# Gate projections of a hybrid encoder layer as Strassen groups of seven products, on eight cores

## The chip, the cores and the metric

The kernel runs on the 8 cores of one Trainium2 chip. Each core has TensorE (PE) for matmuls, VectorE (DVE), ScalarE (ACT), GpSimd (POOL) and SyncE (SP), working memory (SBUF) and eight accumulator banks (PSUM) of 128x512 f32. The metric is the device time of the slowest core in microseconds. The eight cores don't talk to each other: each has half of the tokens of one of four sequences.

## The reference

One encoder layer over (4, 4096, 1024). The parts that matter here:

```python
h = rmsnorm(x, norm1_g)
z = h @ w_in                       # NA q/k/v | Fourier input | memory q | 3 branch gates
gates = sigmoid(z[..., o0:] + b_gate).reshape(B, S, 3, D_MODEL)
y_na  = neighbourhood_attention_2d(qa, ka, va, na_rpb) @ w_na_o
y_f   = fourier_mix(f_u) @ w_f
y_mem = memory_cross_attention(qm, km, vm) @ w_mem_o
merged = gates[:, :, 0] * y_na + gates[:, :, 1] * y_f + gates[:, :, 2] * y_mem
x = x + merged @ w_out
h2 = rmsnorm(x, norm2_g)
x = x + square(relu(h2 @ w_ff1)) @ w_ff2
```

## The kernel before

Each core holds h for its 2048 own tokens as `HT` (8 chunks of 128 input features by the tokens, bf16), and the three branch inputs `oT`, `omT` and `Z` (4 chunks each). The program of each engine is written out by hand, in order, with semaphores between the engines. A sum on VectorE that waits holds up all that stands behind it on VectorE, and so for each engine.

The gate stage (`tensor_prog`, L894 to L908) loops over 8 output tiles `dc` of 128 features, 4 token blocks `tb` of 512 and 3 branches in the order `BR = (0, 2, 1)`, called pos 0, 1, 2. Each of these 96 rounds makes a gate product of 8 matmuls (128x128 weights, 128x512 tokens) into one bank and a branch product of 4 matmuls into the next; the eight banks are used in the ring `RING`. ScalarE takes the sigmoid of the gate bank into an f32 tile in SBUF (L1207), VectorE multiplies that tile by the branch bank (L1464), and for pos 1 and 2 adds two f32 tiles in SBUF (L1470); the last sum is written as bf16 into `mT`. GpSimd's queue carries the weight loads: one DMA per `dc` brings three gate tiles and two branch tiles (L554, cast from f32 to bf16).

Before the stage lies the column transform of the Fourier branch, whose tiles z 0 to 19 use the same ring of banks: L826 on TensorE, copied out by ScalarE and VectorE (L1283). ScalarE copies tiles 0 and 4 of every five, VectorE tiles 1, 2 and 3, three copies each. Still earlier the memory attention runs, in which GpSimd squares the queries (L479) and VectorE scales them (L1380, two inputs in SBUF).

After the stage comes the output projection (L935): 32 products of 8 matmuls over six banks, VectorE adds x (L1499), then the norm and the FFN. From its third step on the FFN's first matrix is already multiplied by Strassen's scheme (L944 `first_product`, `combine` at L1513 to L1528 on VectorE, the weight sums of `sum_weights` at L560 to L564 on GpSimd, `snapshot` on ScalarE), and its second matrix at L1015, added by VectorE at L1539.

Loads of x for the residual are issued by SyncE (L454): block 0 when the memory attention is done, blocks 1 to 3 after the last branch product. GpSimd issues the first FFN weights (L548, L549) when the column transform is done.

Of the kernel before, what the change touches and what calls it, by code (L numbers as in the profile page):

```python
# [155 lines left out]

def products_before(n):

    return 8 * n if n < 2 else 16 + 14 * (n - 2)
# [10 lines left out]
def build():  # L170
# [10 lines left out]
    wg_d = dram("w_gate", [8, 128, 4096], F32)  # L181
# [18 lines left out]
    with st:  # L200
# [71 lines left out]
        wg = [reg(R1_OFF + 4096 * i, 4096) for i in range(2)]  # L272
        gws = [b[:, 0:3072].rearrange("p (b k c) -> p b k c", b=3, k=8) for b in wg]
        wos = [b[:, 3072:4096].rearrange("p (b k c) -> p b k c", b=2, k=4) for b in wg]
# [4 lines left out]
        tmpf = [regf(R1_OFF + 20480 + 1024 * i, 512) for i in range(6)]  # L279
# [85 lines left out]
        d_wg, d_wout = [sem("d_wg%d" % i) for i in range(2)], sem("d_wout")  # L365
# [33 lines left out]
        def gate_banks(idx):  # L399
            return ps[RING[(2 * idx + 4) % 8]], ps[RING[(2 * idx + 5) % 8]]  # L400
# [10 lines left out]
        def sync_prog(e):  # L411
# [44 lines left out]
            e.wait_ge(v_mo, 16)  # L456
            load_x(0)
# [14 lines left out]
        def gpsimd_prog(e):  # L472
# [125 lines left out]

        def merged_mul(idx):
            return (idx // 3) * 5 + (1, 2, 4)[idx % 3]  # L600


        def tensor_prog(e):
# [277 lines left out]
            for dc in range(8):  # L881
                s = dc % 2
                e.wait_ge(d_wg[s], 16 * (dc // 2 + 1))
                for tb in range(4):
                    tsl = slice(tb * 512, (tb + 1) * 512)
                    for pos, br in enumerate(BR):
                        idx = (dc * 4 + tb) * 3 + pos
                        pg, py = gate_banks(idx)
                        if idx >= 4:
                            e.wait_ge(a_g, idx - 3)  # L890
                        else:
                            z_taken(e, 12 + 2 * idx)
                        for k in range(8):
                            ins = e.matmul(pg[:], lhsT=gws[s][:, br, k, :], rhs=h_rows(k, 8 * tb, 8), start=(k == 0), stop=(k == 7))  # L894
                        ins.then_inc(p_g, 1)
                        if idx >= 4:
                            e.wait_ge(v_m, merged_mul(idx - 4))
                        else:
                            z_taken(e, 13 + 2 * idx)
                        if idx == 2:  # L900
                            z_taken(e, 18)
                            z_taken(e, 19)
                        for k in range(4):
                            if br == 1:
                                ins = e.matmul(py[:], lhsT=Wf2[:, k, dc * 128:(dc + 1) * 128], rhs=Z[:, k, tsl], start=(k == 0), stop=(k == 3))  # L905
                            else:
                                att = oT if br == 0 else omT
                                ins = e.matmul(py[:], lhsT=wos[s][:, br // 2, k, :], rhs=att[:, k, tsl], start=(k == 0), stop=(k == 3))  # L908
# [838 lines left out]
```

## Time and profile before

| | us |
|---|---|
| median of 3 runs (lowest, highest) | 1096.21 (1094.86, 1096.88) |
| the profiled execution's own time | 1094.65 |
| its span, slowest core (all cores) | 1093.1 (1089.7 to 1093.1) |
| TensorE busy | 1050.9, 96% |
| VectorE, ScalarE, GpSimd busy | 688.1 (63%), 549.2 (50%), 165.0 (15%) |
| granted TensorE clock, mean over the span | 0.995 to 0.999 of full speed |

A time is that of the slowest core, from launch to end; the span is the part between its first and last instruction in the trace. Busy shares are means over stages that have different limits: what a change in one stage is worth has to be read from that stage.

### The profile page before, as it was taken

To read this page: it belongs to the slowest core of one execution; us is meant where nothing else is said; L and a number is where in the kernel's file an instruction comes from. 1 tells how busy PE (TensorE), PEld (TensorE's weight loads), DVE (VectorE), ACT (ScalarE), POOL (GpSimd) and SP (SyncE) were. 2 spreads that over 40 slices of the span, in tenths; PEclk is the share of its full clock that TensorE was granted. 3 is DMA by queue.
4 is the path that set the end of the run, shared out by engine and by line. 5 is a ranking of instruction groups with operands and counts; after the bars stand their busy time and mean duration, and the time that the engine had idled before them with its cause. 6 is when DMAs were issued, how large, how long until landed. Compare 5 with 4: busy or idle time off the path is not lost.

```text
span 1093.1 us, 18946 instructions; the slowest of 8 cores (1089.7 to 1093.1 us)
## 1 busy us (share of the span) xinstructions
PE 1050.9 (96%) x5586; PEld 512.0 (47%) x5586; DVE 688.1 (63%) x1182; ACT 549.2 (50%) x1007; POOL 165.0 (15%) x271
## 2 busy tenths in 40 slices
PE   3899999999998999999999999999999999999998
PEld 2345456666544444444444444444444444444443
DVE  3667866666666544444444466677777777677777
ACT  3588889999697322222222245433434444444440
POOL 0000154450230000000000000432131404040000
PEclk9899999999999999999999999999999999999999
DMA  8695643553393942210120650204041322222008
GB/s 264 211 224 191 181 78 73 100 102 74 67 204 79 189 76 39 39 34 11 34 39 1 179 129 1 39 1 78 1 78 19 60 39 40 40 40 39 1 13 296
DMA packets 28865, 92.96 MB, mean 85 GB/s; under 512 B 2656, under 2 KB 15072, under 8 KB 21984
## 3 DMA queue, kind: packets, MB, share of 16 engines
q0 software_dynamic: 7648, 40.90, 21.0%
q1 hardware_dynamic: 21120, 50.86, 15.4%
q8 instruction: 50, 0.82, 0.3%
q14 instruction: 47, 0.39, 0.1%
HBM read 117.96 MB, written 12.58 MB: 119 GB/s over the span
## 4 chain that ended last, share of the span: by engine, by line
PE 86%; ACT 6%; issue 4%; DVE 2%; DMA 1%; ACTq 0%; SPq 0%; DVEq 0%
PE ps L1015 20%; PE ps L944 15%; PE ps L894 15%; PE ps L908 5%; PE ps L935 5%; PE ps L706 4%; PE ps L963 3%; PE ps L905 3%; PE ps L672 2%; PE ps L731 2%; PE ps L667 2%; PE ps L744 1%; ACT arena L1144 1%; PE ps L762 1%; DMA arena<-w_qkv 1%
## 5 line engine op out<-in xcount | busy, mean ns | idle before, releaser
L1015 PE MATMUL ps<-arena 128*128 128x512 bf16 x1024 | 223.5, 379 | 0.0
L1539 DVE TENSOR_TENSOR arena<-ps,arena 128x512 f32<-128x512 f32 x256 | 173.6, 690 | 44.6 <-DVE arena L1539 29.6
L894 PE MATMUL ps<-arena 128*128 128x512 bf16 x768 | 181.5, 379 | 0.0
L944 PE MATMUL ps<-arena 128*128 128x512 bf16 x784 | 171.5, 379 | 0.0
L1207 ACT ACTIVATE arena<-ps,vec 128x512 f32<-128x512 f32 x96 | 66.0, 687 | 180.8 <-PE ps L894 180.7
L1015 PEld LDWEIGHTS ps<-arena 128*128 128x128 bf16 x1024 | 100.2, 98 | 120.8
L1464 DVE TENSOR_TENSOR arena<-arena,ps 128x512 f32<-128x512 f32 x96 | 66.1, 688 | 131.6 <-PE ps L908 94.6
L944 PEld LDWEIGHTS ps<-arena 128*128 128x128 bf16 x784 | 76.7, 98 | 92.5
L894 PEld LDWEIGHTS ps<-arena 128*128 128x128 bf16 x768 | 75.1, 98 | 90.4
L1236 ACT ACTIVATE arena<-ps 128x512 f32<-128x512 f32 x28 | 16.7, 597 | 168.4 <-PE ps L944 168.4
L1254 ACT ACTIVATE arena<-arena 128x512 bf16<-128x512 f32 x112 | 70.5, 630 | 10.6 <-ACT arena L1249 0.4
L1144 ACT ACTIVATE arena<-ps 128x512 bf16<-128x512 f32 (+1 forms) x136 | 72.4, 614 | 1.5 <-PE ps L731 1.3
L706 PE MATMUL ps<-arena 128*128 128x512 bf16 x256 | 66.5, 383 | 3.9 <-ACT arena L1155 3.1
L1414 DVE TENSOR_TENSOR arena<-arena 128x1024 bf16<-128x1024 bf16 (+2 forms) x64 | 45.8, 716 | 34.3 <-ACT arena L1144 17.2
L908 PE MATMUL ps<-arena 128*128 128x512 bf16 x256 | 65.8, 379 | 1.1 <-issue 1.1
L1293 DVE SCALAR_TENSOR_TENSOR arena<-arena,vec 128x256 bf16<-128x256 f32 x136 | 55.5, 482 | 8.5 <-ACT arena L1048 8.4
L935 PE MATMUL ps<-arena 128*128 128x512 bf16 x256 | 60.1, 379 | 0.0
L672 PE MATMUL ps<-arena 128*128 128x512 bf16 x256 | 59.5, 379 | 0.2
L1470 DVE TENSOR_TENSOR arena<-arena 128x512 f32<-128x512 f32 x64 | 44.3, 692 | 6.7
L1249 ACT ACTIVATE arena<-ps 128x512 f32<-128x512 f32 x56 | 32.7, 584 | 28.7 <-PE ps L944 28.7
L706 PEld LDWEIGHTS ps<-arena 128*128 128x128 bf16 x256 | 33.1, 146 | 21.3 <-issue 11.4
L1323 DVE SCALAR_TENSOR_TENSOR arena<-ps,vec,arena 128x512 bf16<-128x512 f32 x36 | 26.8, 750 | 24.1 <-ACT arena L1065 24.1
(147 smaller groups left out, 1365.3 us busy)
## 6 DMA issues: line engine op xcount, KB each, us to landing
arena<-xT SPq DMA_DIRECT2D x22, 1024.0 KB, 9.6
arena<-w_ff POOLq DMA_DIRECT2D x16, 1024.0 KB, 9.0
arena<-w_gate POOLq DMA_DIRECT2D x8, 1024.0 KB, 8.5
y<-arena SPq DMA_DIRECT2D x15, 512.0 KB, 3.8
arena<-w_qkv SPq DMA_DIRECT2D x6, 1024.0 KB, 15.3
arena<-nabias_e POOLq DMA_DIRECT2D x4, 1024.0 KB, 9.8
xscratch<-arena SPq DMA_DIRECT2D x64, 64.0 KB, 2.2
arena<-xscratch SPq DMA_DIRECT2D x2, 2048.0 KB, 32.8
```

Source lines behind the costliest of these rows:

```text
L672: ins = e.matmul(out, lhsT=w, rhs=h_rows(k, 8 * a, 8), start=(k == 0), stop=(k == 7))
L706: ins = e.matmul(out, lhsT=HT[:, k, i:4096:32], rhs=wu[:, k, :], start=(k == 0), stop=(k == 7))
L894: ins = e.matmul(pg[:], lhsT=gws[s][:, br, k, :], rhs=h_rows(k, 8 * tb, 8), start=(k == 0), stop=(k == 7))
L908: ins = e.matmul(py[:], lhsT=wos[s][:, br // 2, k, :], rhs=att[:, k, tsl], start=(k == 0), stop=(k == 3))
L935: ins = e.matmul(out_bank(w)[:], lhsT=wout[:, k, d * 128:(d + 1) * 128], rhs=mT[:, k, tb * 512:(tb + 1) * 512], start=(k == 0), stop=(k == 7))
L944: ins = e.matmul(bank_of(P, j)[:], lhsT=lhsT[:, k, (P % 2) * 128:(P % 2) * 128 + 128], rhs=rhs[:, k, :], start=(start and k == 0), stop=(k ...
L1015: ins = e.matmul(second_bank(i)[:], lhsT=w2s[c % 2][:, fc, d * 128:(d + 1) * 128], rhs=aTb[n % 2][:, fc, (i // 8) * 512:(i // 8) * 512 + 512],
L1144: e.activation(out=PTr[par][:, bi * 512:bi * 512 + ncol], in_=ps[SCORE_BANKS[use % 4]][:, 0:ncol], func=AF.Exp).then_inc(a_e, 1)
L1207: e.activation(out=tmpf[3 * (setn % 2) + pos], in_=gate_banks(idx)[0][:], func=AF.Sigmoid, bias=vec[:, bcol:bcol + 1]).then_inc(a_g, 1)
L1254: e.activation(out=aTb[n % 2][:, fc, half * 512:half * 512 + 512], in_=t, func=AF.Square).then_inc(a_at, 1)
L1464: e.tensor_tensor(out=sg, in0=sg, in1=gate_banks(idx)[1][:], op=ALU.mult).then_inc(v_m, 1)
L1539: e.tensor_tensor(out=x1[tb][:, d, :], in0=second_bank(i)[:], in1=x1[tb][:, d, :], op=ALU.add).then_inc(v_f2, 1)
```

## The change

The gate products of a pair of output tiles (256 features), a pair of token blocks (1024 tokens) and the two halves of the 1024 inputs form a 2x2 by 2x2 block product, and are made by Strassen's seven products of 4 matmuls in place of eight. There are 24 groups, `GROUPS = (dcp, p, pos)`: 4 pairs of output tiles, 2 pairs of token blocks, 3 branches. The first three groups (pair 0, token pair 0) are still made plainly, 4 products of 8 matmuls; the other 21 use seven products in four banks, the other four banks hold the four branch products of the group.

- TensorE: per Strassen group M3, M4, M1, then M5, M2, M7 added onto them in the same banks, then M6, then the four branch products.
- ScalarE: copies M3 out (`snapshot_gate`) before M5 is added onto it; the sigmoids of two quarters read PSUM, those of the other two read VectorE's tiles.
- VectorE: six combinations (`combine_gates`, one input in PSUM, one in SBUF), four multiplications by the branch banks, and for pos 1 and 2 four additions of two SBUF tiles. During the first groups it also makes the sums and differences of the tokens, for each pair three sums and two in-place differences of 128x2048 bf16.
- GpSimd: the five weight sums and differences of each of the 12 gate tiles (128x512 bf16, both inputs in SBUF), between its weight loads. A tile's DMA now brings one branch of one pair.
- SyncE: x block 0 is loaded in two parts, late in the stage and after its last addition, as its place is used for sums; blocks 1 to 3 follow it. The first FFN weights go out after block 1 has landed.

```diff
+GROUPS = [(n // 2, n % 2, pos) for n in range(8) for pos in range(3)]
+PLACES = ((0, 1), (1, 0), (0, 0), (1, 1))
+def gate_products(G):
+    return 4 * G if G < 3 else 12 + 7 * (G - 3)
...
# SyncE
-            e.wait_ge(v_mo, 16)
-            load_x(0)
+            e.wait_ge(p_g, gate_products(21))
+            load_x0(0, 6, d_xr[0])
+            e.wait_ge(v_ad, 64)
+            load_x0(6, 8, d_xr0b)
             e.wait_ge(p_y, 96)
             for tb in range(1, 4):
                 load_x(tb)
...
# GpSimd
-            for dc in range(2):
-                e.dma_start(out=wg[dc], in_=wg_d[dc]).then_inc(d_wg[dc], 16)
+            for pos in range(3):
+                e.dma_start(out=gw[pos], ...).then_inc(d_wg[pos], 16)
+                if pos < 2:
+                    e.dma_start(out=wo[pos], ...).then_inc(d_wo[pos], 16)
...
-            e.wait_ge(p_z, 20)
-            e.dma_start(out=w1s[0], in_=w1_d[0]).then_inc(d_w1[0], 16)
-            e.dma_start(out=w2s[0], in_=w2_d[0]).then_inc(d_w2[0], 16)
...
-            for dc in range(2, 8):
-                e.wait_ge(p_y, 12 * (dc - 1))
-                e.dma_start(out=wg[dc % 2], in_=wg_d[dc]).then_inc(d_wg[dc % 2], 16)
+            def sum_gate_weights(dcp, pos):
+                a11, a12, a21, a22 = gate_weights(pos)
+                sa, s5, s2 = gate_sums[pos]
+                e.wait_ge(d_wg[pos], 16 * (dcp + 1))
+                if dcp == 0:
+                    e.wait_ge(p_g, gate_products(pos + 1))
+                e.tensor_tensor(out=sa, in0=a11, in1=a22, op=ALU.add).then_inc(g_gw, 1)
+                e.tensor_tensor(out=s5, in0=a11, in1=a12, op=ALU.add).then_inc(g_gw, 1)
+                e.tensor_tensor(out=a12, in0=a12, in1=a22, op=ALU.subtract).then_inc(g_gw, 1)
+                e.tensor_tensor(out=s2, in0=a21, in1=a22, op=ALU.add).then_inc(g_gw, 1)
+                e.tensor_tensor(out=a21, in0=a21, in1=a11, op=ALU.subtract).then_inc(g_gw, 1)
+            for G, (dcp, p, pos) in enumerate(GROUPS):
+                n = G // 3
+                if n == 0:
+                    sum_gate_weights(0, pos)
+                if p == 1 and dcp < 3:
+                    e.wait_ge(p_g, gate_products(G + 1))
+                    e.dma_start(out=gw[pos], ...).then_inc(d_wg[pos], 16)
+                    if pos < 2:
+                        e.wait_ge(p_y, 4 * G + 4)
+                        e.dma_start(out=wo[pos], ...).then_inc(d_wo[pos], 16)
+                    if pos > 0:
+                        sum_gate_weights(dcp + 1, pos - 1)
+                if p == 0 and dcp > 0 and pos == 0:
+                    sum_gate_weights(dcp, 2)
...
             e.wait_ge(p_y, 96)
+            e.wait_ge(d_xr[1], 32)
+            e.dma_start(out=w1s[0], in_=w1_d[0]).then_inc(d_w1[0], 16)
             e.wait_ge(d_xr[3], 32)
+            e.dma_start(out=w2s[0], in_=w2_d[0]).then_inc(d_w2[0], 16)
...
# TensorE, a Strassen group
+                    gate_bank_free(G, 0)
+                    e.wait_ge(v_th, 5 if p == 1 else 10)
+                    gate_product(0, a11, d1, True)
+                    gate_bank_free(G, 1)
+                    gate_product(1, a22, d2, True)
+                    gate_bank_free(G, 2)
+                    e.wait_ge(g_gw, sums + 1)
+                    gate_product(2, wsa, tsa, True)
+                    e.wait_ge(a_gs, snaps)
+                    e.wait_ge(g_gw, sums + 2)
+                    gate_product(0, ws5, b22, False)
+                    e.wait_ge(v_gs, made + S_V)
+                    e.wait_ge(g_gw, sums + 4)
+                    gate_product(1, ws2, b11, False)
+                    e.wait_ge(v_gs, made + S_W)
+                    gate_product(2, d7, ts3, False)
+                    gate_bank_free(G, 3)
+                    e.wait_ge(g_gw, sums + 5)
+                    gate_product(3, d6, ts2, True)
...
+                    if G == 0:
+                        z_taken(e, 12 + j)
+                    else:
+                        e.wait_ge(v_m, 4 * (G - 1) + j + 1)
...
# VectorE, a group
+                e.wait_ge(a_gs, G - 2)
+                e.wait_ge(p_g, prod + M4)
+                e.tensor_tensor(out=V, in0=b, in1=V, op=ALU.add).then_inc(v_gs, 1)
...
+                e.tensor_tensor(out=W, in0=c, in1=V, op=ALU.add).then_inc(v_gs, 1)
+                e.wait_ge(a_g, 4 * G + 1)
+                e.tensor_tensor(out=T, in0=V, in1=a, op=ALU.subtract).then_inc(v_gs, 1)
...
+            for G in range(24):
+                if G >= 3:
+                    combine_gates(G)
+                for j in range(4):
+                    sg = gate_set(G % 3)[j]
+                    e.wait_ge(a_g, 4 * G + j + 1)
+                    e.wait_ge(p_y, 4 * G + j + 1)
+                    e.tensor_tensor(out=sg, in0=sg, in1=branch_bank(j)[:], op=ALU.mult).then_inc(v_m, 1)
+                dcp, p, pos = GROUPS[G]
+                for j, (half, tk) in enumerate(PLACES):
+                    if pos > 0:
+                        dc, tb = 2 * dcp + half, 2 * p + tk
+                        e.wait_ge(v_m, 4 * G + j + 1)
+                        if pos == 2:
+                            e.wait_ge(v_ad, 8 * (G // 3) + j + 1)
+                        out = set_x[j] if pos == 1 else mT[:, dc, tb * 512:(tb + 1) * 512]
+                        e.tensor_tensor(out=out, in0=set_x[j], in1=set_y[j], op=ALU.add).then_inc(v_ad, 1)
+                if G == 0:
+                    sum_h(1)
+                    differ_h(1)
+                elif G == 1:
+                    sum_h(0)
+                elif G == 2:
+                    e.wait_ge(p_g, 12)
+                    differ_h(0)
```

## Rows read from the trace of the kernel before

**Rows 1.** The chain that ended last, shares of the span by line.

```profile
PE ps L1015 20%; PE ps L944 15%; PE ps L894 15%; PE ps L908 5%; PE ps L935 5%; PE ps L706 4%; PE ps L963 3%; PE ps L905 3%; PE ps L672 2%; PE ps L731 2%; PE ps L667 2%; PE ps L744 1%; ACT arena L1144 1%; PE ps L762 1%; DMA arena<-w_qkv 1%
```

**Rows 2.** Busy time by stretch, the gate stage: window and length, then each engine.

```profile
core 3: us, PE busy (x) PEld busy (x) DVE busy (x) ACT busy (x) POOL busy (x), PEclk, DMA share, GB/s
358.66:608.66 250.00, 248.87 (x1157) 112.78 (x1155) 112.06 (x170) 68.09 (x100) 5.22 (x9) 1.00 0.26 46
```

**Rows 3.** Timeline, one round: start, length, engine, line, what, idle before and releaser.

```profile
452.40 1.03 PE L905 MATMUL ps<-arena 128*128 128x512 bf16 x4
...
453.26 1.89 PE L894 MATMUL ps<-arena 128*128 128x512 bf16 x8
453.53 0.69 DVE L1464 TENSOR_TENSOR arena<-arena,ps 128x512 f32<-128x512 f32 x1 [1.11 <-PE ps L905]
453.97 0.53 POOL L554 DMA_DIRECT2D arena<-w_gate  x1 [30.55 <-PE ps L905]
```

**Rows 4.** Groups of the gate stage by line and shape: busy, mean ns, idle.

```profile
L1470 DVE TENSOR_TENSOR arena<-arena 128x512 f32<-128x512 f32 x32 | 22.2, 692 | 3.3
```

**Rows 5.** Timeline of VectorE: two operations in a row, one token sum.

```profile
803.21 0.68 DVE L1528 TENSOR_TENSOR arena<-ps,arena 128x512 f32<-128x512 f32 x1
803.80 1.88 DVE L1539 TENSOR_TENSOR arena<-ps,arena 128x512 f32<-128x512 f32 x3
...
681.54 1.22 DVE L1483 TENSOR_TENSOR arena<-arena 128x2048 bf16<-128x2048 bf16 x1
```

**Rows 6.** Timeline, a matmul that waited for VectorE.

```profile
336.27 0.69 DVE L1426 CAST arena<-ps 128x512 bf16<-128x512 f32 x1
...
337.10 0.95 PE L778 MATMUL ps<-arena 128*128 128x512 bf16 x2 [2.87 <-DVE arena L1426]
```

**Rows 7.** Timeline of GpSimd and VectorE in the memory attention.

```profile
285.51 1.04 POOL L479 TENSOR_TENSOR arena<-arena 128x512 bf16<-128x512 f32 x1 [7.16 <-DVE arena L1373]
285.75 1.34 DVE L1380 SCALAR_TENSOR_TENSOR arena<-arena,vec 128x512 bf16<-128x512 f32 x1
...
297.58 1.04 POOL L479 TENSOR_TENSOR arena<-arena 128x512 bf16<-128x512 f32 x1 [1.93 <-DVE arena L1373]
298.31 0.85 DVE L1380 SCALAR_TENSOR_TENSOR arena<-arena,vec 128x512 bf16<-128x512 f32 x1 [0.94 <-ACT arena L1117]
...
300.53 0.68 DVE L1438 TENSOR_TENSOR arena<-ps,arena 128x512 bf16<-128x512 f32 x1
300.82 1.04 POOL L479 TENSOR_TENSOR arena<-arena 128x512 bf16<-128x512 f32 x1 [2.20 <-DVE arena L1373]
...
305.09 0.75 DVE L1380 SCALAR_TENSOR_TENSOR arena<-arena,vec 128x512 bf16<-128x512 f32 x1 [0.64 <-ACT arena L1117]
```

**Rows 8.** Groups of GpSimd: a weight sum of the FFN.

```profile
L560 POOL TENSOR_TENSOR arena<-arena 128x1024 bf16<-128x1024 bf16 x7 | 14.8, 2121 | 104.2 <-DVE arena L1485 55.5 <-DMA arena<-w_ff 48.8
```

**Rows 9.** Timeline, VectorE's runs of eight and GpSimd's copies, alone and together.

```profile
131.00 3.25 DVE L1293 SCALAR_TENSOR_TENSOR arena<-arena,vec 128x256 bf16<-128x256 f32 x8
...
145.04 3.40 DVE L1293 SCALAR_TENSOR_TENSOR arena<-arena,vec 128x256 bf16<-128x256 f32 x8 [0.56 <-ACT arena L1048]
...
145.70 1.59 POOL L494 COPY arena<-arena 64x32 bf16<-64x32 bf16 x4
...
168.59 0.65 POOL L494 COPY arena<-arena 64x32 bf16<-64x32 bf16 x4
```

**Rows 10.** Granted clock by stretch (PEclk), and the gap at 47.51 of the timeline.

```profile
340.00:341.00 1.00, 1.00 (x5) 0.43 (x4) 0.75 (x1) 0.29 (x1) 0.00 (x0) 0.69 0.00 0
...
47.50:49.00 1.50, 1.49 (x11) 1.08 (x12) 1.50 (x2) 0.55 (x2) 0.00 (x0) 1.00 0.00 0
...
47.51 1.03 PE L615 MATMUL ps<-arena,cst 128*128 128x256 bf16 x8 [1.79 <-ACT arena L1039]
```

**Rows 11.** Timeline, VectorE's copies of the column transform.

```profile
351.61 10.23 DVE L1283 CAST arena<-ps 128x256 bf16<-128x256 f32 x36
```

**Rows 12.** Timeline of GpSimd, the square behind the gate weights' DMA issues.

```profile
291.60 1.03 POOL L479 TENSOR_TENSOR arena<-arena 128x512 bf16<-128x512 f32 x1 [0.18 <-DVE arena L1373]
```

**Rows 13.** Timeline of GpSimd, the first work that waits for all x loads.

```profile
634.39 0.53 POOL L568 DMA_DIRECT2D arena<-w_ff  x1 [86.66 <-DMA arena<-xT]
```

More of the change, by code:

```diff
@@ L878, in tensor_prog @@
                 column_dft(q)
[L881 to L884, printed above, removed]
-                    tsl = slice(tb * 512, (tb + 1) * 512)
[L886 to L890, printed above, removed]
-                        else:
[L892 to L908, printed above, removed]
-                        ins.then_inc(p_y, 1)
@@ new lines, in gate_bank_free, with gate_product @@
+            def gate_bank_free(G, j):
+                if G == 0:
+                    z_taken(e, 16 + j)
+                elif G <= 3:
+                    e.wait_ge(a_g, 4 * (G - 1) + j + 1)
+                else:
+                    e.wait_ge(v_gs, 6 * (G - 4) + (S_T, S_U, S_11, S_22)[j])
+            def gate_product(j, lhsT, rhs, start):
+                for k in range(4):
+                    ins = e.matmul(gate_bank(j)[:], lhsT=lhsT[:, k, :], rhs=rhs[:, k, :], start=(start and k == 0), stop=(k == 3), skip_group_check=True)
+                ins.then_inc(p_g, 1)
@@ new lines, in tensor_prog @@
+            for G, (dcp, p, pos) in enumerate(GROUPS):
+                e.wait_ge(d_wg[pos], 16 * (dcp + 1))
+                if G < 3:
+                    for j, (half, tk) in enumerate(PLACES):
+                        gate_bank_free(G, j)
+                        for k in range(8):
+                            ins = e.matmul(gate_bank(j)[:], lhsT=gw[pos][:, k, half * 128:(half + 1) * 128], rhs=h_rows(k, 8 * tk, 8), start=(k == 0), stop=(k == 7))
+                        ins.then_inc(p_g, 1)
+                else:
+                    a11, d7, d6, a22 = gate_weights(pos)
+                    wsa, ws5, ws2 = gate_sums[pos]
+                    b11, d1, d2, b22 = first_tokens(p)
+                    tsa, ts2, ts3 = h_sums[p]
+                    sums = 5 * (3 * dcp + pos)
+                    snaps, made = G - 2, 6 * (G - 3)
+                    gate_bank_free(G, 0)
[17 more added lines that the diff above has]
+                    gate_product(3, d6, ts2, True)
+                if pos < 2:
+                    e.wait_ge(d_wo[pos], 16 * (dcp + 1))
+                for j, (half, tk) in enumerate(PLACES):
+                    dc, tb = 2 * dcp + half, 2 * p + tk
+                    tsl = slice(tb * 512, (tb + 1) * 512)
+                    if G == 0:
+                        z_taken(e, 12 + j)
+                    else:
+                        e.wait_ge(v_m, 4 * (G - 1) + j + 1)
+                    for k in range(4):
+                        if pos == 2:
+                            ins = e.matmul(branch_bank(j)[:], lhsT=Wf2[:, k, dc * 128:(dc + 1) * 128], rhs=Z[:, k, tsl], start=(k == 0), stop=(k == 3))
+                        else:
+                            att = oT if pos == 0 else omT
+                            ins = e.matmul(branch_bank(j)[:], lhsT=wo[pos][:, k, half * 128:(half + 1) * 128], rhs=att[:, k, tsl], start=(k == 0), stop=(k == 3))
+                    ins.then_inc(p_y, 1)
@@ L1197, in scalar_prog, with snapshot_gate, gate_sigmoid @@
                     ins.then_inc(az, 1)
[L1200 to L1207 removed]
+            def snapshot_gate(G):
+                if G > 3:
+                    e.wait_ge(v_gs, 6 * (G - 4) + S_T)
+                e.wait_ge(p_g, gate_products(G) + M3)
+                e.activation(out=snap, in_=gate_bank(0)[:], func=AF.Copy).then_inc(a_gs, 1)
+            def gate_sigmoid(G, j):
+                dcp, p, pos = GROUPS[G]
+                n = G // 3
+                half = PLACES[j][0]
+                bcol = V_BG + BR[pos] * 8 + 2 * dcp + half
+                tile = gate_set(pos)[j]
+                src = tile if G >= 3 and j >= 2 else gate_bank(j)[:]
+                if G < 3:
+                    e.wait_ge(p_g, gate_products(G) + j + 1)
+                elif j < 2:
+                    e.wait_ge(p_g, gate_products(G) + (M5, M2)[j])
+                else:
+                    e.wait_ge(v_gs, 6 * (G - 3) + (S_11, S_22)[j - 2])
+                if pos == 2:
+                    e.wait_ge(v_ad, 8 * n + j + 1)
+                elif n > 0:
+                    e.wait_ge(v_ad, 8 * (n - 1) + 4 + j + 1)
+                e.activation(out=tile, in_=src, func=AF.Sigmoid, bias=vec[:, bcol:bcol + 1]).then_inc(a_g, 1)
+            for G in range(24):
+                if G >= 3:
+                    snapshot_gate(G)
+                for j in range(4):
+                    gate_sigmoid(G, j)
             def norm_rstd(tb):
```

123 lines of the change are left out of this document (78 added, 45 removed).

## The prediction

> **What bounds the kernel now.** I read the chain that ended last first: TensorE carries it, and the gate products and their branch products (L894, L905, L908) are about 23% of it [rows 1]. The view by stretches then shows the gate stage alone: 250.0 us from 358.66, TensorE busy for 248.87 at PEclk 1.00, VectorE for 112, ScalarE for 68, GpSimd for 5 [rows 2]. The stage is 96 rounds of 12 matmuls, 1152 in all; without one bubble of 1.1 us that is 0.216 us per matmul, 0.86 for a product of four (452.40 to 453.26 in [rows 3]). So nothing but the number of matmuls sets its length, and every matmul removed is worth 0.216 us, as long as TensorE is still fed. The timeline of one round gives the hand-overs: VectorE takes a result 0.27 us after its last slot (453.26 to 453.53; I take ScalarE alike) and GpSimd's next DMA issue begins 0.54 us after the last matmul's end (453.43 to 453.97) [rows 3].
>
> **What is removed.** Groups 3 to 23 use 28 gate matmuls where there were 32: 21 x 4 x 0.216 = 18.1 us less on the path. Branch products stay at 16 per group. A Strassen group is then 44 x 0.216 = 9.50 us. Call 0 the start of its first matmul: M3 ends at 0.86, M4 1.73, M1 2.6, M5 3.46, M2 4.32, M7 5.19, M6 6.05, the branches 6.9, 7.8, 8.6, 9.5.
>
> **What is added on VectorE.** Per group six combinations and four multiplications, and after groups of pos 1 and 2 four additions: 38 operations in three groups, where there were 20. An operation of 128x512 lasts 0.69 us [rows 4], but two that don't wait for each other start 0.60 apart (803.21, 803.80) [rows 5]. 38 x 0.60 = 23 us fit under 28.5 of TensorE, so VectorE is not the bound by its sum; its order is what counts. M2 waits for V, the first combination. V stands in VectorE's queue behind the additions of the group before, which stand behind the multiplication that needs the last branch. Counted from the new group's start: multiplication 0.27, additions from 0.87 at 0.60 each, V from 3.27 to 3.96, and 0.14 from VectorE's end to the matmul that waited (336.96 to 337.10) [rows 6]: M2 starts at 4.10 where it could at 3.46. **Stall 0.64** at each boundary behind pos 1 or pos 2; none behind pos 0, where V ends at 2.7. If additions were spaced by their own 0.69 instead, it is 0.45 more each, 5.9 over 13 boundaries; I take 0.60, as nothing in them waits for its neighbour. Behind M2 are M7, M6 and the branches, so the whole group moves. ScalarE does five operations of 0.69 in 9.5 us and has room (sigmoid of M5 3.72 to 4.41, before VectorE asks for it at 4.67); GpSimd's sums are needed two groups after they are made.
>
> Group 3 is worse: two in-place differences of the tokens (128x2048, 1.22 us, about 1.13 apart by the same overlap) [rows 5] also stand in front of V: 0.87 + 2.4 + 2.27, V ends 6.23, stall 2.9. The other eight token sums lie in groups 1 and 2, whose first multiplication comes only at 8.05; they end by 7.8 even behind the additions.
>
> **What GpSimd's sums do to that.** 60 sums of 128x512 read SBUF twice; a sum of 128x1024 takes 2.12 us [rows 8], a square of 128x512 1.04 [rows 7]: 1.04 each, five in a row 5.2. VectorE's additions also have both inputs in SBUF. The trace has that meeting: at 285.51 a GpSimd operation runs to 286.55, VectorE's L1380 with two SBUF inputs, started at 285.75, lasts 1.34 and ends 0.54 after it; undisturbed it lasts 0.75. Four such cases, the last at 298.31, all end 0.54 to 0.55 after GpSimd. With one input in PSUM (300.53 beside 300.82) it stays at 0.68 [rows 7]. So the addition is shut out until GpSimd's operation ends. In the other direction: eight back-to-back VectorE operations take 3.25 alone and 3.40 beside GpSimd's copies, while four copies that take 0.65 need 1.59, one for each VectorE operation [rows 9]: they take turns. I carry this over: addition 0.55, sum 1.04, addition 0.55.
>
> Where they meet: (a) in each change to the next pair (groups 4 to 5, 10 to 11, 16 to 17) GpSimd waits for the last branch, issues one DMA (0.70 to 1.23) [rows 3] and sums from 1.27. Addition 1 has begun at 0.87 and ends 1.56; then sum to 2.54, addition to 3.09, sum, addition to 4.68, sum, addition to 6.27, V to 6.87, M2 at 7.01: **stall 3.55**. (b) One group later five sums begin 1.27 after M6, so the fourth lies at 0.93 of the next group and the fifth behind: additions end 2.5, 4.1, 4.7, 5.3, V 5.9, M2 6.04: **stall 2.58**. The third set of five waits for its DMA, falls into a pos 0 group and meets no addition. Group 3 has one more sum in between: stall 3.9. The combinations and multiplications read PSUM and are not touched. The rule of the Trainium skill (SBUF — State Buffer, section Who interferes with whom) is that a VectorE instruction with two SBUF inputs and a GpSimd instruction that reads SBUF exclude each other for a whole instruction; by it the sum is the one below, and without it 1091.8.
>
> Stalls: 3.9 + 3 x 3.55 + 3 x 2.58 + 7 x 0.64 = 26.8 us, against 18.1 gained.
>
> **The clock.** After an idle 2.87 us in front of 337.10 [rows 6] the granted clock fell to 0.50 (the level of 1.2 GHz) and between 340 and 341 was 0.69 on average, so back at 2.4 from about 340.6; after 1.79 it stayed whole [rows 10]. 3.5 us at half rate cost 1.75. Seven gaps are of 2.58 to 3.9: from 0 to 7 x 1.75 = 12.3. Before 337 TensorE had already been idling, here it comes from full work, so I count two of the four longest: 3.5.
>
> **Edges.** The first gate product now needs the bank of z tile 16, not 12. VectorE copies twelve of these tiles, three copies each, from 351.61 to 361.84 [rows 11], 0.85 a tile: tile 12 is the eighth, done 358.4, as the stage begins (358.66); tile 16 is the tenth, done 360.1. That is 1.6 (0.4 if the bubble of the start goes with it). GpSimd issues five weight DMAs where it issued two, ahead of a square that waited only 0.18 after them [rows 12]: about 1.4 later, in a stretch with small gaps: 0.9 (0 to 1.4). SyncE's remaining x loads go out about 3.5 later, behind the last addition; before, the last had landed by 634.39, 25.7 after the stage [rows 13], and the second block is first needed behind 70 matmuls, 15 after it: hidden, and the six output banks (10 us) cover a late one. The first FFN weights, moved behind that block, are needed behind 288 matmuls, 62 us after the stage: hidden; if the x loads ran on into that, they would stop TensorE there.
>
> **Sum.** -18.1 + 26.8 + 3.5 + 1.6 + 0.9 = +14.7 on the profiled execution's 1094.65 (span 1093.1): 1109.4. The median of the runs stands 1.6 above that execution: 1111.
>
> **Rivals.**
> - No clash that matters (GpSimd gives way, or the sums fall beside the additions): 13 x 0.64 + 2.9 = 11.2 of stalls, -18.1 + 11.2 + 2.5 = -4.4: 1091.8, faster. It decides as soon as the clash costs under 4.4 in all. For it: additions and sums have not met in this stage, which has no sums. Against: [rows 7]. Chance 0.20.
> - VectorE keeps the port once it has it: (a) costs 0.64, (b) one wait, 1.5; -1.8: 1094.4, no change. Against: [rows 9]. Chance 0.09.
> - The clock falls at all 14 stalls: 24.5 in place of 3.5: 1132. The skill (TensorE: Matmul & The Clock Gate, section A second HAM failure mode) tells of short idle gaps between groups of matmuls that make the clock swing. Against it stand gaps of 1.79 at full clock [rows 10]. Chance 0.05.
> - The whole gain arrives, V early enough everywhere: 1081. That needs additions behind V, which the order rules out. Chance 0.03.
>
> **Numbers.** The forecast has 0.63, its own range 1105 (no clock loss, edges at their low ends) to 1120 (all seven gaps). To hold 8 in 10 the range reaches to the first rival: 1090 to 1120. Taking 0.2% (2.2 us) as what a measurement can tell: faster 0.23, same 0.09, slower 0.68.
>
> **What would show it.** The gate stage 257 to 270 us long; TensorE idle in front of M2, released by VectorE; additions of 1.5 us beside GpSimd's sums at three pair changes and 0.69 elsewhere; PEclk below 1 behind the longest gaps. If additions keep 0.60 beside running sums, the step on the port is wrong, and with it the sign.

## The result, and the profile after

The changed kernel takes 1149.81 us (median of 9 runs) where the kernel before takes 1095.19 (median of 10): ratio 1.0493, 95% interval 1.0482 to 1.0505. It is slower, as forecast, but by 54.6 us where 14.7 were forecast, and the time lies far above the range. Some executions of a program on all eight cores fall into a slower state, in which the cores of one die show a lower granted clock; ratios, here and below, compare the others.

Busy time by stretch, kernel after, core 2 (the slowest): the whole gate stage, then 10 us around group 3, then 4.8 us behind a long stall, then 30 us without a clash. Columns as in [rows 2].

```profile
core 2: us, PE busy (x) PEld busy (x) DVE busy (x) ACT busy (x) POOL busy (x), PEclk, DMA share, GB/s
358.41:662.20 303.79, 247.71 (x1047) 107.31 (x1068) 241.38 (x296) 79.85 (x118) 78.81 (x75) 0.90 0.16 30
391.00:401.00 10.00, 4.68 (x16) 1.72 (x16) 8.44 (x10) 1.46 (x3) 2.53 (x2) 0.81 0.00 0
426.70:431.50 4.80, 4.56 (x11) 1.69 (x13) 2.60 (x4) 0.95 (x2) 0.00 (x0) 0.53 0.00 0
460.00:490.00 30.00, 28.63 (x130) 12.78 (x132) 24.30 (x38) 9.94 (x15) 1.10 (x2) 1.00 0.17 27
```

The stage has grown from 250.0 us [rows 2] to 303.8, so the loss is all here. TensorE is busy for as long as before although it has 84 matmuls less, at PEclk 0.90 in place of 1.00: there are stalls and a clock loss. Behind a long stall (third line) the granted clock is 0.53, near the lower of TensorE's two levels (1.2 GHz); without a clash (last line) it is whole.

The waits of TensorE in that stretch, kernel after (who waited, for whom: us in total, times, longest), and then the page's groups of VectorE's additions (L1625, before L1470) and of its multiplications (L1616):

```profile
PE ps L950 <- DVE arena L1592: 54.6, 14, 8.6
```

```profile
L1625 DVE TENSOR_TENSOR arena<-arena 128x512 f32<-128x512 f32 (+1 forms) x64 | 84.9, 1387 | 0.0
L1616 DVE TENSOR_TENSOR arena<-arena,ps 128x512 f32<-128x512 f32 x96 | 65.6, 686 | 19.8 <-PE ps L1001 14.3
```

L950 is the line of all seven gate products of a Strassen group; the one that waits for V (L1592) is M2. The wait is where the prediction put it, 14 times, but it adds up to 54.6 us instead of 26.8. The additions (both inputs in SBUF) last 1387 ns on average in place of 692 [rows 4]; the multiplications, with one input in PSUM, stay at 686.

The timeline of TensorE, kernel after: M2 behind group 2, behind the pair change (groups 4 to 5), one group later, and an ordinary one.

```profile
398.41 5.28 PE L950 MATMUL ps<-arena 128*128 128x512 bf16 x12 [5.32 <-DVE arena L1592]
...
426.72 1.01 PE L950 MATMUL ps<-arena 128*128 128x512 bf16 x2 [6.43 <-DVE arena L1592]
427.95 3.74 PE L950 MATMUL ps<-arena 128*128 128x512 bf16 x9 [0.22 <-DVE arena L1598]
431.53 3.62 PE L998 MATMUL ps<-arena 128*128 128x512 bf16 x16
...
447.19 3.57 PE L950 MATMUL ps<-arena 128*128 128x512 bf16 x8 [8.58 <-DVE arena L1592]
...
469.18 2.75 PE L950 MATMUL ps<-arena 128*128 128x512 bf16 x12 [0.60 <-DVE arena L1592]
471.76 3.62 PE L998 MATMUL ps<-arena 128*128 128x512 bf16 x15
```

The ordinary stall is 0.60 (forecast 0.64), seven times. The pair change costs 6.43 (3.55) and the group behind it 8.58 (2.58), three times each; group 3 costs 5.32 (3.9). Behind these seven the twelve matmuls that follow need 4.8 to 5.1 us up to the branches (426.72 to 431.53) where 2.58 (469.18 to 471.76) is their time at full clock: 2.2 to 2.3 each, 2.7 with the next branches in group 3, some 16 us in all. A group without a stall lasts 9.50 (455.46 to 464.96), just as the prediction summed it.

Why so long, the timelines of VectorE and of GpSimd show, kernel after, at the pair change and one group later:

```profile
416.94 0.69 DVE L1616 TENSOR_TENSOR arena<-arena,ps 128x512 f32<-128x512 f32 x1 [0.17 <-PE ps L1001]
417.54 6.52 DVE L1625 TENSOR_TENSOR arena<-arena 128x512 f32<-128x512 f32 x1
...
435.86 8.67 DVE L1625 TENSOR_TENSOR arena<-arena 128x512 bf16<-128x512 f32 x1
```

```profile
417.38 0.53 POOL L609 DMA_DIRECT2D arena<-w_branch  x1 [2.92 <-PE ps L1001]
417.92 1.17 POOL L594 TENSOR_TENSOR arena<-arena 128x512 bf16<-128x512 bf16 x1
...
422.37 1.14 POOL L598 TENSOR_TENSOR arena<-arena 128x512 bf16<-128x512 bf16 x1
432.25 0.57 POOL L606 DMA_DIRECT2D arena<-w_gate  x1 [8.74 <-PE ps L950]
432.84 1.17 POOL L594 TENSOR_TENSOR arena<-arena 128x512 bf16<-128x512 bf16 x1
...
442.84 1.14 POOL L598 TENSOR_TENSOR arena<-arena 128x512 bf16<-128x512 bf16 x1
```

One addition waits through a whole run of sums: it lasts 6.52 us and ends 0.55 after the fifth sum (422.37 + 1.14 = 423.51; 417.54 + 6.52 = 424.06). One group later ten sums stand in a row: the third set's weights, issued at 432.25, land 5.2 us later, before the fifth sum ends at 438.44. The addition ends 0.55 after the tenth (443.98 and 444.53). Nobody took a turn. Yet behind group 2 of the same trace GpSimd's timeline shows one:

```profile
390.82 1.15 POOL L597 TENSOR_TENSOR arena<-arena 128x512 bf16<-128x512 bf16 x1
391.94 1.60 POOL L598 TENSOR_TENSOR arena<-arena 128x512 bf16<-128x512 bf16 x1
```

Here an addition that began at 391.04 ended at 392.5, and the sum behind it took 1.60 instead of 1.15: it gave way. What decides between the two became the question of the last three experiments.

### The profile page after: what moved, and what is told of

Same layout as the page of the kernel before. It is cut to its first block, busy times and chain, and to the rows that moved or that the text cites. A ratio compares the mean times of both kernels' runs of the same rounds, so it can differ in the third digit from the quotient of the medians.

```text
span 1146.2 us, 19451 instructions; the slowest of 8 cores (1142.7 to 1146.2 us)
## 1 busy us (share of the span) xinstructions
PE 1042.0 (91%) x5396; PEld 506.2 (44%) x5502; DVE 820.9 (72%) x1318; ACT 562.5 (49%) x1028; POOL 242.7 (21%) x343
## 4 chain that ended last, share of the span: by engine, by line
PE 75%; issue 9%; ACT 8%; DVE 6%; DMA 1%; ACTq 0%; DVEq 0%; SPq 0%
PE ps L1108 19%; PE ps L1037 15%; PE ps L950 10%; PE ps L1001 5%; PE ps L1028 5%; PE ps L764 3%; PE ps L1056 2%; PE ps L998 2%; PE ps L730 2%; DVE arena L1625 2%; PE ps L959 2%; ACT arena L1237 2%; PE ps L725 2%; PE ps L789 1%; PE ps L820 1%
## 5 line engine op out<-in xcount | busy, mean ns | idle before, releaser
L1108 PE MATMUL ps<-arena 128*128 128x512 bf16 x1005 | 222.5, 379 | 1.0
L950 PE MATMUL ps<-arena 128*128 128x512 bf16 x575 | 147.8, 412 | 55.6 <-DVE arena L1592 54.6
L1037 PE MATMUL ps<-arena 128*128 128x512 bf16 x767 | 170.6, 379 | 0.9
L1108 PEld LDWEIGHTS ps<-arena 128*128 128x128 bf16 x1024 | 100.2, 98 | 120.8
L950 PEld LDWEIGHTS ps<-arena 128*128 128x128 bf16 x588 | 60.1, 104 | 138.4 <-issue 82.0
L1037 PEld LDWEIGHTS ps<-arena 128*128 128x128 bf16 x784 | 76.7, 98 | 92.5
L1316 ACT ACTIVATE arena<-ps,vec 128x512 f32<-128x512 f32 x54 | 37.1, 688 | 126.5 <-PE ps L950 68.1
L1351 ACT ACTIVATE arena<-ps 128x512 f32<-128x512 f32 x28 | 16.7, 598 | 167.8 <-PE ps L1037 167.8
L1625 DVE TENSOR_TENSOR arena<-arena 128x512 f32<-128x512 f32 (+1 forms) x64 | 84.9, 1387 | 0.0
L1616 DVE TENSOR_TENSOR arena<-arena,ps 128x512 f32<-128x512 f32 x96 | 65.6, 686 | 19.8 <-PE ps L1001 14.3
L764 PE MATMUL ps<-arena 128*128 128x512 bf16 x238 | 62.3, 382 | 6.7 <-ACT arena L1248 2.6
L1028 PE MATMUL ps<-arena 128*128 128x512 bf16 x251 | 59.5, 379 | 0.3
L730 PE MATMUL ps<-arena 128*128 128x512 bf16 x250 | 59.0, 379 | 0.5
L1001 PE MATMUL ps<-arena 128*128 128x512 bf16 x252 | 57.7, 380 | 0.2
L1316 ACT ACTIVATE arena<-arena,vec 128x512 f32<-128x512 f32 x42 | 28.9, 719 | 39.7 <-DVE arena L1604 34.5
L1364 ACT ACTIVATE arena<-ps 128x512 f32<-128x512 f32 x56 | 32.7, 584 | 28.7 <-PE ps L1037 28.7
L1438 DVE SCALAR_TENSOR_TENSOR arena<-ps,vec,arena 128x512 bf16<-128x512 f32 x36 | 26.8, 750 | 24.3 <-ACT arena L1158 24.3
## 6 DMA issues: line engine op xcount, KB each, us to landing
arena<-nabias_e POOLq DMA_DIRECT2D x4, 1024.0 KB, 10.7
```

The costliest lines, as they stand in the source:

```text
L730: ins = e.matmul(out, lhsT=w, rhs=h_rows(k, 8 * a, 8), start=(k == 0), stop=(k == 7))
L764: ins = e.matmul(out, lhsT=HT[:, k, i:4096:32], rhs=wu[:, k, :], start=(k == 0), stop=(k == 7))
L950: ins = e.matmul(gate_bank(j)[:], lhsT=lhsT[:, k, :], rhs=rhs[:, k, :], start=(start and k == 0), stop=(k == 3), skip_group_check=True)
L1001: ins = e.matmul(branch_bank(j)[:], lhsT=wo[pos][:, k, half * 128:(half + 1) * 128], rhs=att[:, k, tsl], start=(k == 0), stop=(k == 3))
L1028: ins = e.matmul(out_bank(w)[:], lhsT=wout[:, k, d * 128:(d + 1) * 128], rhs=mT[:, k, tb * 512:(tb + 1) * 512], start=(k == 0), stop=(k == 7))
L1037: ins = e.matmul(bank_of(P, j)[:], lhsT=lhsT[:, k, (P % 2) * 128:(P % 2) * 128 + 128], rhs=rhs[:, k, :], start=(start and k == 0), stop=(k ...
```

## The experiments

**1. Sums moved behind the additions.** From group 2 on GpSimd waits, before each set of sums that met them, until VectorE's additions are done (in group 2 its token sums and differences too).

```diff
+                    if pos == 2:
+                        e.wait_ge(v_th, 10)
                     sum_gate_weights(0, pos)
...
                     if pos > 0:
+                        e.wait_ge(v_ad, 8 * n + 4 * pos)
                         sum_gate_weights(dcp + 1, pos - 1)
```

> The changed kernel with the same work; GpSimd only waits with its weight sums until VectorE's additions of the same boundary are done (two waits more on GpSimd, no operation changed). Theory P (the port): VectorE's additions with two SBUF inputs are shut out while GpSimd's sums run, and that is the loss. Then additions go back to 0.69 us each, the gaps in front of M2 are 0.60 at 13 boundaries and about 3 at group 3, the clock stays whole: 1095.2 - 18.1 + 10.8 + 2 = 1090 us. Theory O (the order): what costs is V behind the additions and M2 behind V, whatever GpSimd does at that time; then the time stays near 1150.

1091.61 us, ratio 0.9967 (0.9954 to 0.998), 58 less than the changed kernel. The waits of TensorE, and its timeline at group 3 and at the pair change:

```profile
PE ps L953 <- DVE arena L1595: 10.7, 14, 2.9
```

```profile
397.32 4.26 PE L953 MATMUL ps<-arena 128*128 128x512 bf16 x12 [2.88 <-DVE arena L1595]
...
418.77 2.75 PE L953 MATMUL ps<-arena 128*128 128x512 bf16 x11 [0.60 <-DVE arena L1595]
```

Thirteen stalls of 0.60 and one of 2.88: the first rival's stalls (11.2) and its time (1091.8). So the clash and what the clock lost to it are the whole loss. The sum agrees: -18.1 + 10.7 + 1.5 (start) + 1.7 (clock behind the 2.88) = -4.2, beside -3.6 measured.

**2. Sums one at a time.** Each sum waits until the one before is done.

```diff
+                for i, (out, in0, in1, op) in enumerate(...):
+                    if base + i > 0:
+                        e.wait_ge(g_gw, base + i)
+                    e.tensor_tensor(out=out, in0=in0, in1=in1, op=op).then_inc(g_gw, 1)
```

> The changed kernel, but each of GpSimd's weight sums waits for the end of the one before, so that a short gap lies between two sums. Theory P1: GpSimd keeps the port through a run of sums only because the next sum is already there when one ends (they overlap by 0.04 us); with the gap the addition that waits gets its turn, as I had forecast: stalls of 3.9, 3 x 3.55, 3 x 2.58 and 7 x 0.64, 26.8 us in place of 54.6, and clock losses between 0 and 17: 1106 to 1123. Theory P2: GpSimd wins every time whatever the gap: 1150 or a little more. Theory P3: VectorE gets all its additions through in the first gap: about 1095.

1125.58 us, ratio 1.0278 (1.0264 to 1.0293), 2.6 above the expected range. The waits, the page's groups of sums (L598) and additions (L1625), and TensorE's timeline at the pair change:

```profile
PE ps L950 <- DVE arena L1592: 32.7, 14, 6.2
```

```profile
L598 POOL TENSOR_TENSOR arena<-arena 128x512 bf16<-128x512 bf16 x60 | 79.9, 1332 | 31.3 <-PE ps L959 23.9
L1625 DVE TENSOR_TENSOR arena<-arena 128x512 f32<-128x512 f32 (+1 forms) x64 | 63.1, 1045 | 0.0
```

```profile
425.15 4.44 PE L950 MATMUL ps<-arena 128*128 128x512 bf16 x12 [3.47 <-DVE arena L1592]
```

Now they do take turns (the longest addition is 1.645 us), and the pair change costs 3.47, the forecast's 3.55. So there the forecast's arithmetic was right for the rule that it assumed. The group behind costs 3.73 to 4.07, as ten sums still follow one another there, and group 3 costs 6.22. But even with turns the kernel would be at 1125.6: -18.1 + 32.7 + 1.5 leaves 14.3 of the 30.4 for the clock, where the forecast had 3.5.

**3. The seven long gaps filled.** TensorE makes 24 to 38 matmuls for nobody (their result is not used) ahead of its wait for V.

```diff
+                    idle = {3: 24, 5: 28, 6: 38, 11: 28, 12: 38, 17: 28, 18: 38}.get(G, 0)
+                    if idle:
+                        gate_bank_free(G, 3)
+                    for i in range(idle):
+                        e.matmul(gate_bank(3)[:], lhsT=a22[:, i % 4, :], rhs=b22[:, i % 4, :], start=True, stop=True, skip_group_check=True)
```

> The changed kernel, but in the seven long gaps in front of M2 TensorE multiplies 24 to 38 matmuls into a bank that M6 overwrites afterwards (222 matmuls more, no result used). Theory C: the half clock behind those gaps comes from TensorE's idling and costs about 2.4 us each, 16.6 in all; with the gaps filled PEclk stays 1.00, the gaps' own 54.6 us stay: 1149.8 - 16.6 = 1133. Rival: the slow stretch behind a gap is not the clock's doing or is hidden behind VectorE: 1150.

1135.29 us, ratio 1.0349 (1.0332 to 1.0366). TensorE's timeline at the place that 447.19 was above, busy through the wait and at full clock behind it:

```profile
435.95 8.37 PE L983 MATMUL ps<-arena 128*128 128x512 bf16 x38
444.71 2.75 PE L950 MATMUL ps<-arena 128*128 128x512 bf16 x12 [0.40 <-DVE arena L1597]
```

The additions wait as long as before (85.0 us in all); only the clock is back (0.995 to 0.997 on every core, 0.969 to 0.972 without). So the clock's part is 14.5 us by the medians, and 15.8 by the two ratios (1.0493 less 1.0349); the count from the timeline above was 16, the forecast 3.5.

**4. GpSimd makes the additions too**: the loop moves from VectorE's program to GpSimd's, ahead of the sums, so that behind the first groups, with their token sums, no VectorE operation has two SBUF inputs beside them.

```diff
+                for j, (half, tk) in enumerate(PLACES):
...
+                    e.wait_ge(v_m, 4 * G + j + 1)
...
+                    e.tensor_tensor(out=out, in0=set_x[j], in1=set_y[j], op=ALU.add).then_inc(v_ad, 1)
```

> The changed kernel, but GpSimd makes the 64 branch additions, in front of its sums; VectorE keeps what reads PSUM. Theory P with the order: V no longer stands behind additions, and nothing on VectorE is shut out except the token sums of the first groups: 1095.2 - 18.1 + 2, plus about 2.4 at group 3 and up to 1 at each pair change where GpSimd's additions come late: 1080 to 1086. Rival: GpSimd's additions (1.04 us or more each, in one queue with loads and sums) come so late that W, T and the sigmoids wait for them: 1095 or more.

1095.81 us, ratio 1.0012 (1.0001 to 1.0022): no gain, and 10 above the range expected; the time is the rival's. The half of the additions that writes mT as one group of GpSimd's, GpSimd's timeline one group behind a pair change, and TensorE's there:

```profile
L615 POOL TENSOR_TENSOR arena<-arena 128x512 bf16<-128x512 f32 x32 | 41.6, 1330 | 19.4 <-DVE arena L1628 19.3
```

```profile
480.40 1.17 POOL L594 TENSOR_TENSOR arena<-arena 128x512 bf16<-128x512 bf16 x1
...
486.55 4.95 POOL L615 TENSOR_TENSOR arena<-arena 128x512 bf16<-128x512 f32 x4
491.46 1.14 POOL L594 TENSOR_TENSOR arena<-arena 128x512 bf16<-128x512 bf16 x1
```

```profile
492.57 2.70 PE L962 MATMUL ps<-arena 128*128 128x512 bf16 x8 [1.97 <-DVE arena L1608]
```

An addition takes 1.33 us there on average, and four of them stand behind five sums: they end at 491.5, and M7 waits 1.97, three times, for W (L1608), which needs their buffers. Behind that gap eight matmuls take 2.70 instead of 1.89, and the granted clock is 0.50 from 494 to 496. Group 3 waits 3.51 besides. In these places the clash is gone, and the queue has taken its place.

**5. Additions woven between the combinations**: two before V, the others after V and W, with the sums moved as in 1. The token differences of the first pair go one group later, out of the way of group 3's V.

```diff
+                add_branch(G - 1, 0)
+                add_branch(G - 1, 1)
...
                 e.tensor_tensor(out=V, in0=b, in1=V, op=ALU.add).then_inc(v_gs, 1)
+                add_branch(G - 1, 3)
...
                 e.tensor_tensor(out=W, in0=c, in1=V, op=ALU.add).then_inc(v_gs, 1)
+                add_branch(G - 1, 2)
...
-                elif G == 2:
+                elif G == 3:
                     e.wait_ge(p_g, 12)
                     differ_h(0)
```

> Additions stay on VectorE but are woven between the next group's combinations (two in front of V, one in front of W, one in front of T), the two token differences of the first pair go one group later, and GpSimd's sums wait for the additions as in e1. Theory P with the order: V ends at about 2.7 of its group, M2 does not wait anywhere except 0.4 at group 4: 1095.2 - 18.1 + 2 + 0.5 = 1080. Rival: VectorE's 38 operations in three groups are themselves too many (over 0.69 apart in this order), or a sum that ends late still meets additions: 1088 or more.

1081.5 us, ratio 0.9877 (0.9863 to 0.9891). The waits that are left in the stage:

```profile
PE ps L963 <- DVE arena L1402: 1.3, 1, 1.3
PE ps L954 <- DVE arena L1610: 0.8, 2, 0.5
PE ps L954 <- DVE arena L1615: 0.7, 2, 0.4
```

So 18.1 for the removed matmuls holds within 1.6 us: -18.1 + 2.8 = -15.3, beside -13.7 measured. What the 1.6 are is not shown.

**6. The same, with the two sets of four PSUM banks exchanged**, so that the first gate products wait for z tiles 12 to 15 as before.

```diff
         def gate_bank(j):
+            return ps[RING[4 + j]]
+
+        def branch_bank(j):
             return ps[RING[j]]
...
```

> The woven version with the two sets of four banks exchanged: the first gate product takes the bank of z tile 12, as the kernel before did, and the first branch product that of tile 16. If the wait of 1.3 to 1.5 us at the stage's start is that bank and nothing else, the time is 1081.5 - 1.4 = 1080; if another hand-over takes its place there (the table load of the first sigmoid, or the last column copies), it stays at 1081.5.

1080.43 us, ratio 0.9865 (0.9842 to 0.9889). Its interval overlaps that of 5, so the 1.1 us is not shown. In the waits of TensorE the one for VectorE at the start is gone, but an idle stretch that the trace puts to no other engine stands behind the first nine matmuls instead:

```profile
PE ps L963 <- issue: 2.0, 1, 2.0
```

**7. GpSimd's DMA issue moved behind the five sums.**

```diff
-                    e.dma_start(out=gw[pos], ...)
                     if pos < 2:
+                        e.dma_start(out=gw[pos], ...)
                         e.wait_ge(p_y, 4 * G + 4)
-                        e.dma_start(out=wo[pos], ...)
                     if pos > 0:
                         sum_gate_weights(dcp + 1, pos - 1)
+                    if pos < 2:
+                        e.dma_start(out=wo[pos], ...)
+                    else:
+                        e.dma_start(out=gw[pos], ...)
```

> Open is when an addition that finds GpSimd's sums running is let in. In the changed kernel additions took a turn ahead of the last sum in groups 1 and 2, where GpSimd issues no DMA ahead of its sums, and were shut out for a whole run in groups 4, 5, 10, 11, 16, 17, where a DMA issue (0.53 us) stands right ahead of the sums. Here that issue is moved behind the five sums: at the pair change the five start 0.54 us earlier, 0.16 before the first addition, with nothing ahead of them; one group later five start at once and the last five wait some 5 us for their weights. Run theory (a run of sums without a pause keeps the port, DMA issue or not): at the pair change the first addition lasts until 0.55 behind the fifth sum, some 6.0 us, stalls 5.9 in place of 6.43; one group later it ends 0.55 behind the fifth sum of five, stall about 2.5 in place of 8.58; 1130 us. Issue theory (the DMA issue ahead is what keeps additions out): additions take turns with the sums, none lasts over 1.7 us, stalls about 3.5 and 2 as the forecast had them; 1121 us.

1119.59 us, ratio 1.0196 (1.0128 to 1.0263): the second theory (the issue's). The timelines of GpSimd and of TensorE at the pair change:

```profile
419.17 1.15 POOL L594 TENSOR_TENSOR arena<-arena 128x512 bf16<-128x512 bf16 x1 [2.59 <-PE ps L1004]
420.29 1.60 POOL L595 TENSOR_TENSOR arena<-arena 128x512 bf16<-128x512 bf16 x1
421.84 1.60 POOL L596 TENSOR_TENSOR arena<-arena 128x512 bf16<-128x512 bf16 x1
```

```profile
426.40 4.33 PE L953 MATMUL ps<-arena 128*128 128x512 bf16 x12 [3.99 <-DVE arena L1595]
```

Every sum after the first gives way once, without any wait between them; the longest addition is 1.642 us. The stalls are 3.99 and 1.98.

**8. The run of ten cut in two**, with the DMA issue left ahead of the first five.

```diff
                 if p == 0 and dcp > 0 and pos == 0:
+                    e.wait_ge(v_ad, 8 * n)
                     sum_gate_weights(dcp, 2)
```

> The last five of the ten sums wait until VectorE's additions of that group are done; the DMA issue stays ahead of the first five. Run theory (the port is kept as long as the next sum is there): the addition that began at 435.86 is let in behind the fifth sum instead of the tenth, lasts some 3.1 us in place of 8.67, stall 3.0 in place of 8.58 at three places, the pair changes stay at 6.43: 5.55 x 3 = 16.6 less, 1133 us. Issue theory (the DMA issue ahead keeps additions out for about 8 us, however many sums there are): the addition still lasts 8 us, 1150 us. Turns theory (shut out only for one sum): it lasts 1.7 us, stall about 1.6; 1129 us.

1129.88 us, ratio 1.0292 (1.0223 to 1.036). TensorE's timeline at both places, and VectorE's addition at the second:

```profile
427.04 1.01 PE L951 MATMUL ps<-arena 128*128 128x512 bf16 x2 [6.42 <-DVE arena L1593]
...
441.70 4.21 PE L951 MATMUL ps<-arena 128*128 128x512 bf16 x11 [3.05 <-DVE arena L1593]
```

```profile
435.92 3.13 DVE L1626 TENSOR_TENSOR arena<-arena 128x512 bf16<-128x512 f32 x1
```

The pair change is as in the changed kernel, and the group behind falls from 8.58 to 3.05, where 3.0 was expected of a port that is kept to the end of the run, however long that is: the addition lasts 3.13 in place of 8.67. The time lies nearer to the 1129 of the turns theory than to the 1133 of the run theory, but it is the stalls that tell: they fell by 16.7 (54.6 to 37.9), as the run theory had it, and beside the other 3.2 us stands a higher granted clock (0.98 over the span in place of 0.97). So the issue theory in the form "about 8 us, however many sums" falls, and neither theory of 7 and 8 is whole: in these two runs the issue ahead decides whether additions are shut out, the run decides for how long.

**9. A pause between the issue and the sums.**

```diff
+                    if pos == 1:
+                        e.wait_ge(p_g, gate_products(G + 1) + 2)
+                    if pos == 2:
+                        e.wait_ge(p_y, 4 * G + 2)
                     if pos > 0:
                         sum_gate_weights(dcp + 1, pos - 1)
```

> With the DMA issue moved behind the sums additions took turns, so the issue ahead has to do with the shutting out; open is whether it does so itself, or because the sums then follow it without a pause. Here the issue stays ahead of the sums, and GpSimd pauses about 1.0 us between the two: it waits for the second product of the next group at the pair change, and for the second branch product one group later. The sums begin 1.0 later, no wait for VectorE is added. Pause theory (sums that begin after GpSimd has stood still let additions in): no addition lasts over 1.7 us; at the pair change two or three of the four additions are done before the first sum, stall 1.3 to 2.9 in place of 6.43; one group later four turns, stall about 4; 1121 us. Issue theory (an issue ahead within the last microseconds keeps additions out): the additions stay shut out to the end of the run, which comes 1.0 later: stalls 6.3 and 9.6; 1152 us.

1115.38 us, ratio 1.0192 (1.0174 to 1.0211), 5.6 below the pause theory's 1121 and far from 1152. The timelines of GpSimd around one pause, and of TensorE at both places:

```profile
426.85 0.57 POOL L606 DMA_DIRECT2D arena<-w_gate  x1
428.09 1.15 POOL L594 TENSOR_TENSOR arena<-arena 128x512 bf16<-128x512 bf16 x1 [0.68 <-PE ps L1002]
...
431.43 1.59 POOL L597 TENSOR_TENSOR arena<-arena 128x512 bf16<-128x512 bf16 x1
432.99 1.59 POOL L598 TENSOR_TENSOR arena<-arena 128x512 bf16<-128x512 bf16 x1
```

```profile
423.39 2.75 PE L954 MATMUL ps<-arena 128*128 128x512 bf16 x11 [1.56 <-DVE arena L1596]
...
437.54 3.57 PE L954 MATMUL ps<-arena 128*128 128x512 bf16 x8 [4.49 <-DVE arena L1596]
```

With 0.68 and 0.87 us of standing still between the issue and the first sum, the longest addition is 1.709 us and the sums give way, although an issue still stands ahead of them and ten sums follow one another. So in this stage sums that follow the issue without a pause shut VectorE out until their run ends, and sums that begin after a wait take turns. Whether the wait does it or the 0.7 us since the issue, these runs don't separate, nor do they show why.

It is no rule for all that GpSimd does. The copies of [rows 9], in the kernel before, also stood right behind an issue and took turns all the same:

```profile
144.90 0.53 POOL L520 DMA_DIRECT2D arena<-nabias_i  x1
145.47 0.29 POOL L490 COPY arena<-arena 64x128 bf16<-64x128 bf16 x1
```

The issue ends at 145.43, the first copy begins 0.04 later, and the four copies behind it are those that need 1.59 in [rows 9]. They are shorter than the sums and have one input instead of two; no run tells which difference counts.

## Why the prediction was wrong

- **Fewer matmuls, 18.1 us.** Right within 1.6: experiment 5, with hardly a stall left, gives 13.7 of it, and its waits are 2.8.
- **Stall 0.64 behind pos 1 and pos 2.** Right in place and size: 0.60.
- **Group 3.** 2.9 for the token differences alone was 2.88 in experiment 1. With the sums 5.32 instead of 3.9: additions took 1.48 and 1.64 there, so more than one sum was in the way.
- **Additions are shut out, operations with a PSUM input are not.** Right: 1387 ns beside 686. By the Trainium skill (SBUF — State Buffer, section Who interferes with whom) a VectorE instruction with two SBUF inputs contends with a GpSimd instruction that reads SBUF, and the ports that they share are an exclusive lock. The traces agree that the two shut each other out. Experiments 2, 7 and 9 fit a lock for one instruction (longest additions 1.645, 1.642 and 1.709 us, one sum and itself); in the changed kernel it lasted to the end of a run of five or ten (6.52 and 8.67 us), and there the measurement decides.
- **"They take turns."** This is the step that failed. It was carried over from VectorE's runs beside GpSimd's copies [rows 9] to long sums that start right behind a DMA issue of the same engine (417.38 + 0.53 to 417.92), and those kept the port to the end of their run. Among the rivals VectorE kept the port; that GpSimd could was not one of them. The stalls (a) and (b) became 6.43 and 8.58 for 3.55 and 2.58: 3 x 2.88 + 3 x 6.00 = 26.6 of the 27.8 that the stalls exceeded the sum by (54.6 less 26.8). Experiment 9 removes the shutting out by a pause alone; experiment 2 shows that the arithmetic of the pair change held once turns were taken (3.47).
- **The third set of sums** was placed into a pos 0 group, behind its DMA. It ran on directly behind the second set, as its weights came in 5.2 us; experiment 8 prices that at 8.58 - 3.05 = 5.5 at three places. So 5.5 of the 6.00 above needed both errors: with turns the same ten sums cost 3.73 to 4.07 (experiment 2), with only five and no turns 3.05.
- **The clock, two gaps of 1.75.** The second wrong size: it fell behind all seven long gaps, about 2.2 us each; experiment 3 gives back 14.5 to 15.8, where 3.5 were forecast. Full work ahead of a gap did not protect the clock, as I had argued from 337.10. The rival in which it falls at all 14 stalls is wrong as well: behind 0.60 it stayed whole. A gap of 1.97 us (experiment 4) already cost it, with the clock at 0.50; gaps of 1.56 (experiment 9, 1.00 behind it) and 1.79 [rows 10] did not. The Trainium skill (TensorE: Matmul & The Clock Gate, section A second HAM failure mode) tells of TensorE idling briefly between groups of matmuls until the clock swings: here it swung behind the long gaps and not behind the seven of 0.60.
- **Edges.** The first gate product waited 1.52 for the z copies (forecast 1.6). The stage starts 2.2 later on core 2 than before, so 0.7 is left for GpSimd's longer queue (forecast 0.9), not tested by itself. x loads and FFN weights are hidden, as forecast.

On core 2 the stage's balance is -18.1 + 54.6 + 16 = +52.5; it grew by 54.9 (248.9 before on that core), so 2.4 us have no name. The direction came out right although both terms of loss were too small: even with turns the loss outweighs the gain (experiment 2), and the errors only added to it. The size missed by a factor of nearly four: by the step on turns, by the place of the third set, and by the clock.

## What to carry to other kernels

A fixed operation order decides whether fewer matmuls help: the same seven products ran at 1149.8 and at 1081.5 us, and the difference is where VectorE's and GpSimd's two-input SBUF operations lie. Before moving work to GpSimd, list which VectorE operations with both inputs in SBUF can meet it, price a meeting at the whole run of GpSimd's operations as well as at one, and put a wait ahead of the run or the run elsewhere. Price a stall with the clock behind it: here 6.4 us of idle TensorE cost 8.7.

## What the runs showed that I had not expected

- GpSimd's sums that follow its own DMA issue without a pause kept a VectorE addition with two SBUF inputs out to the end of runs of five and of ten (6.52 and 8.67 us); after a pause of 0.68 us each sum that met an addition gave way once (1.59 in place of 1.15). Short copies behind an issue gave way without a pause.
- At the pair change the addition had begun 0.38 us ahead of the first sum by the record (417.54 and 417.92), though 0.16 behind the issue, and was still shut out.
- GpSimd's sum of 128x512 takes 1.15 us with starts 1.11 apart, so 1.04 from a square [rows 7] was a little low; its addition of f32 takes 1.33.
